# 46 float32r products on a zeroed buffer, in four operand placements, ahead of the first token transposes

## The edit

VectorE sets a buffer of 1792 float32 elements on each partition to zero before its first wait. TensorE waits for that and then runs 46 float32r products of a 128 x 128 and a 128 x 512 piece of this buffer into PSUM bank 5; nothing reads the results. The buffer begins at a multiple of 2 KB from `w_hi`. The pieces are taken at four pairs of byte offsets in the buffer: the stationary one at 4096, 4128 or 4192, the moving one at 0 or 96. The first ten products use the third pair (4192, 96), then each pair is used nine times.

```diff
+        at_zeros = at_b + 8 * KB2
+        at_zeros += (at_hi - at_zeros) % KB2
+        zeros = place("zeros", [1280 + T], at_zeros, F32R)
+
+        def warm(offset, n):
+
+            return zeros[:, offset // 4:offset // 4 + n]
+
+        warm_bs = [warm(96, T), warm(0, T), warm(96, T), warm(0, T)]
+        warm_as = [warm(4096, P), warm(4096, P), warm(4192, P), warm(4128, P)]
...
+        zeros_set = sem("zeros_set")
...
+            pe.wait_ge(zeros_set, 1)
+            for _ in range(10):
+                nc.tensor.matmul(bank[5][:], warm_as[2], warm_bs[2], start=True, stop=True)
+            for left, right in zip(warm_as, warm_bs):
+                for _ in range(9):
+                    nc.tensor.matmul(bank[5][:], left, right, start=True, stop=True)
 
             pe.wait_ge(con_landed, 32)
             pe.wait_ge(xs_ready, TB)
...
+            nc.vector.memset(zeros[:].bitcast(F32), 0.0).then_inc(zeros_set, 1)
             dve.wait_ge(sq_ready, TB)
```

## The computation

```python
def rms_norm(x, g):
    xf = x.astype(jnp.float32)
    y = xf * lax.rsqrt(jnp.mean(xf * xf, axis=-1, keepdims=True) + EPS)
    return (y * g.astype(jnp.float32)).astype(x.dtype)
...
    proj = jnp.einsum('bsd,de->bse', xn, w_in)
```

## Baseline

| what | value |
|---|---|
| time, median of 3 runs | 2243.24 us (2243.22 to 2247.23) |
| span of the profiled execution | 2245.3 us |
| PE busy | 2082.5 us (93%) |
| PEld busy | 1553.8 us (69%) |
| DVE busy | 912.2 us (41%) |
| ACT busy | 659.7 us (29%) |
| POOL busy | 378.4 us (17%) |
| DMA | 365.64 MB, mean 163 GB/s |

### Its profile

One profiled execution on the slowest core, in us unless ns is written; L12 is line 12 of the kernel. 1 busy time (PEld: TensorE's weight loads), 2 busy tenths in 40 slices (PEclk: granted clock), 3 DMA queues, 4 the chain that ended last, 5 costly groups with the idle time before them and its releaser, 6 DMA issues.

```text
span 2245.3 us, 26187 instructions
## 1 busy us (share of the span) xinstructions
PE 2082.5 (93%) x10346; PEld 1553.8 (69%) x10346; DVE 912.2 (41%) x1197; ACT 659.7 (29%) x846; POOL 378.4 (17%) x364
## 2 busy tenths in 40 slices
PE   6997978778987789999899999999999999999998
PEld 5896733223332278888778888877789987888887
DVE  5526350001100056777654333336766234333332
ACT  3434211000100035666542222223223423221222
POOL 0000221000000005455511100112444001100100
PEclk9998979999999999999899999999999999999999
DMA  5220279999999952111212222232222222222220
GB/s 210 76 96 17 107 309 417 421 421 421 411 420 421 421 209 75 57 57 57 83 60 91 94 96 92 94 113 94 81 89 102 106 94 94 94 94 94 94 94 38
DMA packets 55936, 365.64 MB, mean 163 GB/s; under 512 B 8768, under 2 KB 8864, under 8 KB 13728
## 3 DMA queue, kind: packets, MB, share of 16 engines
q1 hardware_dynamic: 49392, 350.46, 40.0%
q0 software_dynamic: 6448, 13.82, 1.7%
HBM read 358.43 MB, written 15.26 MB: 166 GB/s over the span
## 4 chain that ended last, share of the span: by engine, by line
PE 70%; DMA 15%; DVE 7%; issue 5%; ACT 2%; POOL 0%; SPq 0%; DVEq 0%; POOLq 0%; ACTq 0%
PE bank L585 19%; PE bank L587 19%; PE bank L586 19%; DMA moe_w<-weights_in 14%; PE bank L847 3%; PE bank L887 2%; PE bank L864 1%; DVE o_tmp L2501 1%; PE bank L997 1%; DVE k_dec L2477 1%; PE bank L713 1%; DMA raw<-weights_in 1%; PE bank L1320 1%; PE bank L1098 1%; PE bank L1110 1%
## 5 line engine op out<-in xcount | busy, mean ns | idle before, releaser
L585 PE MATMUL bank<-u_hi,w_hi 128*128 128x512 f32 x1152 | 464.9, 404 | 0.7 <-issue 0.7
L587 PE MATMUL bank<-u_hi,w_lo 128*128 128x512 f32 x1152 | 457.1, 397 | 0.0
L586 PE MATMUL bank<-u_lo,w_hi 128*128 128x512 f32 x1152 | 456.7, 396 | 0.0
L1907 DVE TENSOR_TENSOR w_lo<-raw,w_hi 128x2048 fp32r<-128x2048 f32 x96 | 232.6, 2423 | 303.1 <-ACT w_hi L1371 302.8
L847 PE MATMUL bank<-moe_w,xe 128*64 128x512 f32 x960 | 232.7, 635 | 64.1 <-DMA moe_w<-weights_in 62.8
L1371 ACT ACTIVATE w_hi<-raw 128x2048 fp32r<-128x2048 f32 x96 | 183.6, 1912 | 275.2 <-PE bank L587 273.6
L585 PEld LDWEIGHTS bank<-u_hi,w_hi 128*128 128x128 f32 x1152 | 217.5, 189 | 54.0 <-issue 3.5
L586 PEld LDWEIGHTS bank<-u_lo,w_hi 128*128 128x128 f32 x1152 | 217.5, 189 | 53.2 <-issue 2.4
L587 PEld LDWEIGHTS bank<-u_hi,w_lo 128*128 128x128 f32 x1152 | 217.3, 189 | 52.8
L847 PEld LDWEIGHTS bank<-moe_w,xe 128*64 128x64 f32 x960 | 82.3, 145 | 212.8 <-issue 212.6
L585 PE MATMUL bank<-w_hi,u_hi 128*128 128x256 f32 (+1 forms) x640 | 192.8, 301 | 6.8 <-issue 6.8
(11 more groups left out here) (470 smaller groups left out, 2833.4 us busy)
## 6 DMA issues: line engine op xcount, KB each, us to landing
moe_w<-weights_in SPq DMA_DIRECT2D x192, 1024.0 KB, 24.3
raw<-weights_in SPq DMA_DIRECT2D x128, 1024.0 KB
y_pairs<-pair_rows SPq DMA_DIRECT2D x4, 1024.0 KB, 5.8
res<-x_in SPq DMA_DIRECT2D x1, 2048.0 KB, 7.7
token_rows<-xn POOLq DMA_DIRECT2D x4, 512.0 KB, 3.5
v_rows<-vals SPq DMA_DIRECT2D x2, 1024.0 KB, 5.3
vals<-v_rows SPq DMA_DIRECT2D x2, 1024.0 KB, 6.6
out<-out_tile SPq DMA_DIRECT2D x4, 512.0 KB, 2.6
```

The lines of the kernel that those rows point to most:

```text
L585: nc.tensor.matmul(out_ap, a_hi, b_hi, start=first, stop=False)
L586: nc.tensor.matmul(out_ap, a_hi, b_lo, start=False, stop=False)
L587: return nc.tensor.matmul(out_ap, a_lo, b_hi, start=False, stop=last)
L1907: nc.vector.tensor_tensor(w_lo[:, n % 2], raw[:, n % RAW], w_hi[:, n % 2].bitcast(F32), ALU.subtract) \
```

## Measured

The kernel needs nearly the same time, 0.16% more.

The changed kernel takes 2247.43 us (median; 2244.79 to 2252.94) against 2244.24 us (2242.02 to 2253.9) for the kernel before in the same set of executions: ratio 1.0016, 95% interval 1.0009 to 1.0022. It is slower by 3.2 us, which is clear of the scatter and inside 0.2%. Executions of this kernel scatter by some 10 us, before and after, so one trace of each doesn't carry a difference of 3 us by itself. The traced execution of the changed kernel has a span of 2248.6 us.

The account below looks back on a forecast made before the run. The prediction took loading and normalising the tokens to set the start's wait, and TensorE to hold 70% of the chain. The products removed nothing from the path, direct sum 0, giving 2243 us, range 2190 to 2251 us.

Parts of the forecast that it names:

- The products fit into the wait: At the start: memset 1.2 us, then 46 products at 0.234 us take 10.8 us, ending near 13 us, before TensorE is wanted.
- A better clock is no gain: At the first token transposes: granted clock already 1.00, which is 2.4 GHz, so waking TensorE gains nothing.
- The products remove nothing from the path: At the start, while TensorE waits for the tokens: the added products take nothing off the path; direct sum 0.
- The slower way: At the start: all 46 products at 1.2 GHz end near 24 us, delay transposes 7 us; 2250 us; slower chance 0.15.
- the case that it gave most weight: Whole kernel: time within 0.2% of the kernel before, chance 0.45.
- The faster way: Whole kernel: early operand placements clear a 9% pace loss on TensorE, up to 140 us, about 2100 us; faster chance 0.40.

## Afterwards

### Why the prediction was wrong

The main cause of the measured 3.2 us is the products on zeros themselves, which the prediction put at nothing, and not the program around them: with the memset, the semaphore and the wait left in and the products taken out the kernel took 2243.79 us, as the kernel before (ratio 0.9999, 0.9990 to 1.0008); with ten products it took 2248.03 us (1.0013, 1.0004 to 1.0022), with all 46 it took 2247.43 us (1.0016, 1.0009 to 1.0022). How the products, over by 15 us, reach the later stages is not shown; that part is marked below.

- **The products fit into the wait.** The prediction had them end near 13 us, before TensorE is wanted. They ended at 15.14 us, and the transposes started at 16.90 us against 16.87 us. This step held, with its terms mis-sized: the memset took 1.55 us and not 1.2 us, the products started at 2.91 us and not 2 us, and they took 12.2 us and not 10.8 us, since the first ten followed each other by 0.372 us and not 0.234 us.
- **A better clock is no gain, since the first transposes already run at 2.4 GHz.** This step failed. It was read from the clock column, which showed 1.00 between 17 and 20.6 us. The work says otherwise: 16 transposes took 3.65 us before and 1.94 us in the changed kernel, and in the kernel with ten products the same 16 took 3.65 us in a stretch where the column showed 0.50. TensorE came to the tokens at 1.2 GHz. The column shows 1.00 at the head of a trace also while the work goes at half pace, as for the first products here, 0.43 us apart. The Trainium skill, "TensorE: Matmul & The Clock Gate", "Part 1: The HAM clock gate", says that the default state is throttled and that activity releases it; the traces agree, with 0.372 us for a product among the first ten and 0.236 us among the next 36.
- **The products remove nothing from the path, so their direct sum is 0.** This step failed: it put what the products do to the time behind them at nothing, and the runs show 3 us for it. At the start the trace of the changed kernel shows one way. The full clock brought little where it was given: the transposes became 1.7 us shorter, but the next thing on the path was VectorE's `u_lo`, so the first real products started 0.37 us earlier (26.51 against 26.88 us). And it was lost again in the longer wait: from 23 to 29.5 us the granted clock was 0.50 and the products followed each other by 0.43 us. The first VectorE instruction on the input projection started 1.11 us later (39.38 against 38.27 us). With 19 more products laid into that wait the clock stayed up and the same instruction started at 37.64 us, 1.74 us sooner, so the fall in the wait is the cause of that delay.
- **The start is not the 3 us.** The kernel before loses its clock at the same place in some executions: in another trace of it the same VectorE instruction starts at 39.25 us, in the two of the changed kernel at 39.38 and 39.53 us. Cut behind the input projection both kernels take the same (186.38 and 186.25 us), and cut at about 260 us too (264.35 and 263.68 us, means apart by -0.24 us, 95% within 1.9 us). So in the mean the 3.2 us do not lie up to there; by that interval at most 1.7 us of them could, and the rest arises behind it.
- **What stays open.** Where the rest of the loss arises, and how, no trace here shows. In the whole kernel the lasting jumps between the first two traces lie where the clock is below full: from 180 to 245 us (clock 0.85 before, 0.76 after, 2.5 us lost), near 1100 us (0.86 and 0.97, 2.4 us regained), near 1740 us (0.98 and 0.95, 1.6 us lost). But such jumps come without the change as well: a second trace of the unaltered kernel regains the 2.4 us near 1100 us too, and a second trace of the changed kernel lost only 0.5 us from 180 to 245 us and ended 0.12 us ahead of the first trace of the kernel before.
- **The traces miss the executions that matter.** Without products 59 of 102 executions took at most 2244.5 us (2243.2 us in their mean; the other 43 took 2247.0 us in theirs). With 10, 46 or 65 products none of 56 did, and the 32 with 46 took 2248.2 us in their mean. Yet all three traces of the whole kernel without products are of longer executions, with spans of 2245.3, 2246.1 and 2246.8 us, and spans here are 1.7 us below the times. So what the products take away was never traced. That the clock's falls carry it is argued, not shown: in the changed kernel the four executions at the highest mean granted clock (0.980) took 2244.79 to 2246.28 us and the four at the lowest (0.973 and 0.974) 2249.53 to 2252.94 us, but this is the scatter inside one kernel. Two things were not tried: a cut between 260 us and the end, and instructions added to TensorE that are no products, so an effect of the longer program itself is not excluded.
- **The slower way that the prediction named** was another: all 46 products at 1.2 GHz, so that they hold the transposes up and the time is 2250 us. It did not happen; they ended 1.76 us before the transposes started. The forecast of 2243 us was of no change; its range, up to 2251 us, held the time by luck, as its upper end came from this way, and slower by less than 0.2% lay in the case that it gave most weight.
- **The faster way, a lasting change of pace by the placements,** did not happen: 21 products of 512 columns took 4.92 us before and after, and the four placements behind the first ten ran at one pace, 36 in 8.51 us.

### What to carry to other kernels

Waking TensorE ahead of its work need not pay: here the woken transposes finished early, TensorE waited for VectorE, and the clock was gone for the products that mattered. Ask what ends the next wait, and whether the clock lasts through it. Even with the clock held up through that wait, 0.63 us won by 38 us did not make the whole kernel faster than before (2245.93 us, ratio 1.0006, 0.9998 to 1.0015). Judge the clock at the head of a trace by the pace of the work, and look for the same instructions at a known clock. When executions of one kernel scatter by 10 us, cut the program short to tell where a loss of 3 us arises, take a second trace of the unaltered kernel before reading a story into the first, and see whether the traced execution is one of the shorter or of the longer ones.

### What the runs showed of the hardware

- Sixteen transposes of 128 x 128 float32 take 3.65 us at granted clock 0.50 and 1.94 us at the full clock; a float32r product of 512 columns takes 0.43 us and 0.234 us.
- Products on zeroed operands wake TensorE: behind 46 of them the first 16 transposes took 1.94 us, without them 3.65 us.
- The clock at the same instructions differs from execution to execution of one unaltered program: the first float32r products ran at full pace in one trace of the kernel before and partly at half pace in the next, which moved the first VectorE instruction on the input projection from 38.27 to 39.25 us.
